# Gate rows turned by transposing DMAs of SyncE's queue in place of TensorE's transposes

## What was changed

The gate stage's tiles take no PSUM bank any more. TensorE's eight transposes and ScalarE's copy of each tile are gone; SyncE issues one transposing DMA for each tile, from `hb` to `hTf`, when the cast is done. The gate product and the reuse of `hb` wait for its landing. The loads of the next block's residual rows move from ahead of the gate stage to behind the issue of its last transposing DMA.

```diff
--- before.py
+++ after.py
@@ -266,8 +266,6 @@
     for n, us in enumerate(extra):
         late.insert(1 + n * (len(late) - n) // (len(extra) - n), (2, us))
     out += late
-    if b < LASTB:
-        out.append((0, [("xres", b + 1, t) for t in range(sum(BLOCKS[b + 1]))]))
     for t in range(nt):
         out.append((2, [("pt", b, t)]))
     for t in range(min(nt, 2)):
@@ -279,6 +277,8 @@
         if t + 2 < nt:
             out.append((0, [("normf", b, t + 2, "ple")]))
         out.append((40, [("ple", b, t, 0)] + (fifth[t] if t < len(fifth) else [])))
+        if b < LASTB and t == nt - 2:
+            out.append((0, [("xres", b + 1, tt) for tt in range(sum(BLOCKS[b + 1]))]))
     out.append((40, [("ple", b, 0, 1)]))
     for t in range(1, nt):
         out.append((40, [("finsq", b, t - 1), ("finrstd", b, t - 1), ("ple", b, t, 1)] + [("fin", b, t - late_fin(b))] * (t >= late_fin(b))))
@@ -719,9 +719,9 @@
             cf = cfs[b % 2]
             if kind == "const":
                 pe_at.wait_ge(*done("ident", 0))
-            elif kind == "normb":
+            elif kind == "normb" and u[3] != "ple":
                 t, w = u[2], u[3]
-                o = take("hT", b, t, w, ring=ring_of("norm", b) if w == "mix" else ring_of("dense", b) if w == "ple" else "all")
+                o = take("hT", b, t, w, ring=ring_of("norm", b) if w == "mix" else "all")
                 ob = bankb("hT", b, t, w)
                 pe_at.wait_ge(*done("hb", b, t, w))
                 for kc in range(8):
@@ -1103,7 +1103,7 @@
                 if b == 0 and t == 0 and h == 0:
                     pe_at.wait_ge(*done("wple", 0))
                 if h == 0:
-                    pe_at.wait_ge(*drained("hT", b, t, "ple"))
+                    pe_at.wait_ge(*done("xT_in%d" % t, b))
                     pe_at.wait_ge(*drained("pt", b, t))
                 o = take("pg", b, t, h, ring=ring_of("dense", b))
                 for kc in range(8):
@@ -1146,11 +1146,6 @@
                 junk_users.append(done("ss", b, t, w))
                 c0 = t * 5 + (45 if w == "mix" else 0)
                 act.activation(out=junk, in_=xmix(b, t) if w == "mix" else xrow(t), func=AF.Square, accum_out=small[:, c0:c0 + 1]).then_inc(*sig("ss", b, t, w))
-            elif kind == "normb":
-                t, w = u[2], u[3]
-                if w == "ple":
-                    act_at.wait_ge(*filled("hT", b, t, w))
-                    act.activation(out=htf(t * 128, t * 128 + 128), in_=bankb("hT", b, t, w).rearrange("p (k c) -> p k c", c=128), func=AF.Identity).then_inc(*drains("hT", b, t, w))
             elif kind == "glu":
                 k = u[2]
                 for r, (c0, c1) in enumerate(rngs(b)):
@@ -1387,7 +1382,7 @@
                 dve_at.wait_ge(*drained("down", b, 1, t))
                 hb_free(t % 2)
                 dve.tensor_copy(out=hbs[t % 2][:], in_=xrow(t)).then_inc(*sig("hb", b, t, w))
-                hb_reader[t % 2] = filled("hT", b, t, w)
+                hb_reader[t % 2] = done("xT_in%d" % t, b)
             elif kind == "nscale":
                 t, w = u[2], u[3]
                 c0 = t * 5 + (45 if w == "mix" else 0)
@@ -2023,6 +2018,12 @@
                 sp_at.wait_ge(*filled("oo", 0, npt, 3))
                 sp_at.wait_ge(*filled("s", 0, npt, 3, 3))
                 sp.dma_start(out=xrow(t), in_=x_s if t >= npt else x_p[t * 128:t * 128 + 128, :]).then_inc(*landed("x_in%d" % t, 0))
+            elif kind == "normf":
+                t = u[2]
+                if t == 0:
+                    sp_at.wait_ge(*filled("up", b, 10, 3, last_range(b)))
+                sp_at.wait_ge(*done("hb", b, t, "ple"))
+                sp.dma_start(out=htf(t * 128, t * 128 + 128), in_=hbs[t % 2][:], transpose=True).then_inc(*landed("xT_in%d" % t, b))
             elif kind == "xres":
                 t = u[2]
                 sp_at.wait_ge(*filled("down", b - 1, 1, sum(BLOCKS[b - 1]) - 1))
```

## The computation

```python
def _layer(x, p, ...):
    h = _rmsnorm(x, norm_mix_g)
    u = h @ w_in                     # conformer group and gated DeltaNet group
    ...
    x = x + jnp.concatenate([conf_out, o], axis=-1) @ w_out
    up, ffn_buf_new = _causal_dwconv(_rmsnorm(x, norm_ffn_g) @ w_up, ffn_buf, ffn_conv_w, ffn_conv_b)
    gate, val = jnp.split(up, 2, axis=-1)
    x = x + (jax.nn.silu(gate) * val) @ w_down
    x = x + (p @ w_ple) * jax.nn.sigmoid(x @ w_ple_gate)
    return x, ...

# then the final RMSNorm; D_MODEL = 1024, D_PLE = 256, D_FF = 2816
# prompt 8 x 2048 rows, sample 128 x 8 rows
```

## The kernel as it stood

| | before |
|---|---|
| time, median of 3 | 1456.83 us |
| profiled execution's own time | 1454.09 us |
| its span, slowest core | 1452.9 us |
| PE busy | 1170.1 us (81%) |
| DVE busy | 738.0 us (51%) |
| ACT busy | 556.8 us (38%) |
| chain that ended last | PE 64%, issue 13%, DVE 10%, ACT 8%, DMA 3% |
| DMA queues, share of 16 engines | GpSimd's 44.6%, SyncE's 7.5% |

### One profiled run, no edit

The page is one execution under the profiler, slowest core; times in us unless marked ns, Lnnn a source line. Parts: engine busy times, 40 slices in busy tenths (PEclk is TensorE's granted clock), DMA queues, the critical chain, the costliest instruction groups (busy, mean ns, idle before and its releaser), DMA issues.

```text
span 1452.9 us, 38004 instructions; the slowest of 8 cores (1437.8 to 1452.9 us)
## 1 busy us (share of the span) xinstructions
PE 1170.1 (81%) x14166; PEld 653.5 (45%) x14318; DVE 738.0 (51%) x1362; ACT 556.8 (38%) x1121; POOL 375.2 (26%) x872
## 2 busy tenths in 40 slices
PE   3786444687799998977999979867898988799995
PEld 1444344343445554443455535534454544455442
DVE  3433567424466655524566556233676656333225
ACT  2451233125545424245455233336555433233104
POOL 3520523112434221214432212012333212112001
PEclk9887565698999999989999999887999999899998
DMA  8841134343465588833555886332444588555551
GB/s 150 168 83 39 27 135 145 59 89 60 74 118 108 100 174 171 175 60 66 106 101 109 170 187 145 61 60 38 88 89 88 87 148 212 90 96 101 100 109 73
DMA packets 31330, 154.67 MB, mean 106 GB/s; under 512 B 3888, under 2 KB 9008, under 8 KB 17328
## 3 DMA queue, kind: packets, MB, share of 16 engines
q0 software_dynamic: 18720, 113.94, 44.6%
q1 hardware_dynamic: 12432, 38.30, 7.5%
HBM read 251.33 MB, written 15.55 MB: 184 GB/s over the span
## 4 chain that ended last, share of the span: by engine, by line
PE 64%; issue 13%; DVE 10%; ACT 8%; DMA 3%; POOL 2%; DVEq 0%; ACTq 0%; SPq 0%; POOLq 0%
PE pb L1043 18%; PE pb L1084 10%; PE pb L754 7%; PE pb L1030 3%; PE pb L847 3%; PE pb L1110 3%; PE pb L1067 2%; PE pb L739 2%; PE pb L743 2%; PE pb L870 1%; PE pb L916 1%; ACT sig L1341 1%; PE pb L728 1%; PE pb L935 1%; DMA xt<-x_p 1%
## 5 line engine op out<-in xcount | busy, mean ns | idle before, releaser
L1043 PE MATMUL pb<-hTf,wr 128*128 128x512 bf16 x1339 | 321.5, 383 | 15.3 <-ACT sig L1341 7.0
L1043 PEld LDWEIGHTS pb<-hTf,wr 128*128 128x128 bf16 x1408 | 132.2, 99 | 153.6 <-issue 24.5
L1084 PE MATMUL pb<-wr,uniA 128*128 128x512 bf16 x681 | 157.3, 379 | 2.2 <-ACT sig L1341 0.7
L754 PE MATMUL pb<-hTa,wr 128*128 128x512 bf16 x478 | 132.8, 430 | 10.6 <-issue 7.0
L1084 PEld LDWEIGHTS pb<-wr,uniA 128*128 128x128 bf16 x704 | 66.8, 98 | 73.1 <-issue 1.1
L1287 ACT ACTIVATE PTm<-pb 128x512 bf16<-128x512 f32 x98 | 58.4, 596 | 103.5 <-PE pb L916 103.4
L1719 DVE SCALAR_TENSOR_TENSOR uniA<-pb,consts_sb,sig 128x512 bf16<-128x512 f32 x88 | 62.0, 747 | 53.2 <-ACT sig L1341 53.0
L754 PEld LDWEIGHTS pb<-hTa,wr 128*128 128x128 bf16 x512 | 52.4, 109 | 78.7 <-issue 41.5
L1581 DVE CAST Pm<-pb 128x512 bf16<-128x512 f32 x81 | 55.6, 686 | 54.2 <-PE pb L921 54.2
L1332 ACT ACTIVATE uniC<-pb 128x512 bf16<-128x512 f32 (+1 forms) x66 | 37.0, 561 | 111.4 <-PE pb L1043 110.3
L1773 POOL DMA_DIRECT2D wr<-w_up x44 | 26.3, 597 | 200.4 <-PE pb L1043 144.4
(11 more groups left out here) (349 smaller groups left out, 2224.3 us busy)
## 6 DMA issues: line engine op xcount, KB each, us to landing
wr<-w_up POOLq DMA_DIRECT2D x44, 1024.0 KB, 8.3
wr<-w_in POOLq DMA_DIRECT2D x24, 1024.0 KB, 9.4
wr<-w_down POOLq DMA_DIRECT2D x16, 1024.0 KB, 9.3
wr<-w_pg POOLq DMA_DIRECT2D x8, 1024.0 KB, 10.2
y_p<-uniC SPq DMA_DIRECT2D x16, 512.0 KB, 4.3
uniC<-x_p SPq DMA_DIRECT2D x13, 512.0 KB, 8.1
uniA<-x_p SPq DMA_DIRECT2D x13, 512.0 KB, 18.3
wr<-w_down POOLq DMA_DIRECT2D x8, 768.0 KB, 8.0
```

The source lines that it names most:

```text
L754: ins = pe.matmul(o[:, 0:c1 - c0], lhsT=w[:, kc, (c % 4) * 128:(c % 4 + 1) * 128], rhs=hta(c0, c1)[:, kc, :], start=kc == 0, stop=kc == 7)
L1043: ins = pe.matmul(o[:, 0:c1 - c0], lhsT=wbuf(("wu", b, i))[:, kc, q * 128:(q + 1) * 128], rhs=htf(c0, c1)[:, kc, :], start=kc == 0, stop=k ...
L1084: ins = pe.matmul(bank("down", b, h, t), lhsT=act_rows(t * 128, t * 128 + 128)[:, k0 + kk, :], rhs=wbuf(("wd", b, h, g))[:, kk, :], start= ...
```

## A guess before measuring

TensorE was taken to bound the gate stage. Three blocks of four at 5.5 us and 6 us for the block of five made 22 us lost, nothing for residual rows: 1479 us, range 1454 to 1525 us.

## Timing with the edit

Slower: a run takes 2.5% more time than it did.

| | before | after |
|---|---|---|
| runs | 1456.37, 1456.83, 1458.79, 1593.88 us | 1495.04, 1497.81, 1523.6, 1532.4 us |
| ratio, 95% interval | | 1.0252 [1.0179, 1.0324] |
| span of the slowest core | 1452.9 us | 1494.0 us |
| TensorE busy | 1170.1 us | 1184.5 us |
| ScalarE busy | 556.8 us | 540.8 us |

The kernel after takes 2.5% longer, about 37 us by the ratio; the interval runs from 1.8% to 3.2%, so a loss is clear and a loss of more than 2% is not certain.

What follows compares the result with a forecast made beforehand.

Steps and rivals of the forecast that it cites:

- the upper part of the range: Gate stage: a landing of 10 us or more costs 10 us a block and makes the residual rows late.
- The change can win at most some 15 us on TensorE: Gate stage: without transposes (about 0.6 us a tile) and copy waits (5.3 us), at most some 15 us over 17 tiles.
- 7 us to landing: Between cast and gate product: a transposing DMA of 256 KB in small pieces, beside weight loads, lands in 7 us.
- The 17.5 us row: Profile of the kernel before: SyncE's 512 KB transfers land in 17.5 us beside the weight loads, 3.8 us on free engines.
- Two cast buffers allow only two in flight, so each pair of tiles costs a further landing: Gate stage, block of four: cast 2 waits for tile 0's landing, so tiles 2 and 3 land near 569 and 571 us.
- About 4.5 us for each block of four, and 1 us for the clock: Gate stage, blocks of four: fourth product 4.5 us later, about 1 us for a clock falling in the gaps; 5.5 each.
- The block of five pays a third round, about 6 us: Gate stage of the block of five: a third round of landings under two cast buffers, about 6 us lost.
- Late residual rows cost nothing, though this is thin: Output projection: residual rows go out near 564 us, land near 582, just ahead of use at 584.14; nothing counted.
- The other side: landings of 3.5 to 4 us bring the time to 1450 us: Gate stage: DMAs land in 3.5 to 4 us, products follow every 2.5 us, the freed transposes show, for 1450 us.

## Review

### Why the prediction was right in direction and range, and where its steps failed

The forecast was 1479 us in a range of 1454 to 1525 us, likeliest within 2%. The kernel took 1495.04 and 1497.81 us in its undisturbed runs, 2.5% more than before (interval 1.8% to 3.2%): in the range, slower as forecast, but on the measured middle beyond the 2% to which the forecast gave the larger chance. The size, 37 us in place of 22 us, is that of the upper part of the range, "a landing of 10 us or more, which costs 10 us a block", with one reason of the two: the landings came that late, but the residual rows held nothing up.

The main cause: the first transposing DMAs of three gate stages, 1056 packets of about 250 bytes each, meet 1 MB weight loads of GpSimd's queue in the DMA engines, whose packets hold some 6.7 KB. They hardly move until the loads are through, and land 10.5, 12.8 and 16.3 us after their issue, while TensorE stands idle. In the third stage small stores of SyncE's own queue stood ahead as well and are part of the 16.3 us. That the meeting costs the time is shown by a pair of runs: with two of these weight loads cut to an eighth in each block, the kernel with the DMAs took 1462.41 us and the kernel without them 1451.2 us. The loss is 10 to 11 us there, and about 37 us with the full loads. That the small packets are the reason is read from the trace (86 packets against 84 in 3 us, with 0.01 MB against 0.56 MB) and was not tested by a run with larger ones.

- "The change can win at most some 15 us on TensorE": nothing of it shows. ScalarE's busy time fell by 16.0 us, off the path. On TensorE 136 transposes are gone, but its busy time in the four stages stayed at 89.8 us against 90.5 us, since more of its work ran at the lower of its two clock levels, 1.2 GHz (eight gate products take 3.57 us right after the long wait and 1.89 us later).
- "7 us to landing", a middle between 3.8 us for a free store and 17.5 us for a load beside weights: this is the term that was mis-sized. A landing took 2.8 us with the engines free, and the first of each of three stages 10.5, 12.8 and 16.3 us beside the weight loads; of 17 landings only one, of 7.4 us, lay near the estimate. The 17.5 us row was the right warning.
- "Two cast buffers allow only two in flight, so each pair of tiles costs a further landing": the second pair was cheap. By then the weights were through, and the fourth tile waited 2.1 us in the first stage. The loss sits ahead of the first product, which came 8.6, 10.7 and 14.7 us later in its stage than before.
- "About 4.5 us for each block of four, and 1 us for the clock": 11.2, 8.2 and 16.9 us were lost. TensorE waited 12.3 to 18.4 us ahead of the first product, where the old form had its transposes and copies. The clock was the smaller term. The eight groups of gate products of a stage, with their companions and without the waits, took some 2.3 us longer than before in the first stage, nothing more in the second and 2.9 us more in the third (an estimate from their start times). In the first two stages the first products had run at the lower level before the change as well.
- "The block of five pays a third round, about 6 us": 2.6 us. Hardly any weight load is under way in that stage, and all its landings took 2.8 us.
- "Late residual rows cost nothing, though this is thin": right. With the residual loads alone issued late the kernel took 1452.9 us, 1.001 of the kernel before, and in the kernel after no engine waited for them either. There they went out at 573.21 us in the first stage and not near 564, but the output projection had moved back too, and first used them at 594.16.
- "The other side: landings of 3.5 to 4 us bring the time to 1450 us": they would not have. With landings of 2.8 us as the rule the kernel was still 10 to 11 us behind its counterpart, as cast, issue and landing put 4.8 us of standing ahead of the first product of the first stage and up to 8.3 us in the others.

Holding the weight loads back until the DMAs had landed brought most landings to 2.8 us, but the kernel took 1501.91 us: the output projection then waited 26.8 us for its weights. At that place the loads come too late for their own reader. Replacing the transposing DMA with a plain copy in the same small pieces left the time at 1491.59 us in its one run, so the transposing itself is not what costs. Issuing the 2 MB of residual loads ahead of the transposing DMAs made it worse, 1513.88 us in one run.

### What to carry to other kernels

Before a DMA is put between two engines in a stage, look at what the other queues have in the DMA engines at that moment, and at the size of its packets beside theirs: in this kernel a transfer of 250-byte packets advanced by about one packet for each 6.7 KB packet of the weight loads. Price two cases, free engines (2.8 us here) and behind the loads (10 to 16 us here), and not a mean of them. A wait ahead of TensorE can cost twice, as idle time and as a lower granted clock behind it (14.7 and 2.9 us in the third stage here, 10.7 us and nothing in the second). Moving the big loads away only helps if their own reader has slack.

### What the runs showed of the hardware that was not expected

- Two queues with work shared the engines by packets and not by bytes in the third stage: 84 packets against 86 in 3 us, with 0.56 MB against 0.01 MB. In the first stage the later one got none for about 4 us, against 102 packets of the other.
- A transposing DMA of 128x1024 bf16 landed in 2.8 us with the engines free, a plain copy in the same pieces in 2.3 us at the least and 2.9 us in the median. The Trainium skill, Advanced Engine Details and Errata, section X-Bar Transpose (TRN2), calls transposing DMAs as fast as ordinary ones; the two kernels nearly agree, 1491.59 us with plain copies against 1495.04 us.
- SyncE's queue took 1.2 us to issue one transposing DMA and 0.6 us for the plain copy. While the weight loads were under way one issue took up to 9.9 us, with the residual loads ahead in the same queue up to 17.9 us, and with the short weight loads 2.9 us at the most. So the long issues are those made while earlier DMAs were still under way.
